# Weight tiles of a hybrid decoder layer handled in halves of 512 KB

## What was changed

Every tile is loaded, split and multiplied as two halves of 1024 columns, with one semaphore count per half. The raw ring has twelve halves (six tiles) where it had four tiles, each split part has six halves (three tiles) where it had four tiles, and the splits run two tiles ahead instead of three. The early tile and the 512-column pieces at the end are gone.

```diff
-RAW_N, PART_N, ACC_N = 4, 4, 3
-
-AHEAD = 3
-
-IN_PIECES = 3
+RAW_N, PART_N, ACC_N = 12, 6, 3
+HW = QW // 2
+
+AHEAD = 2
...
-        raw = sb("raw", [P, RAW_N, QW])
-        w_hi = sb("w_hi", [P, PART_N, QW], F32R)
-        w_lo = sb("w_lo", [P, PART_N, QW], F32R)
+        raw = sb("raw", [P, RAW_N, HW])
+        w_hi = sb("w_hi", [P, PART_N, HW], F32R)
+        w_lo = sb("w_lo", [P, PART_N, HW], F32R)
...
+        def half_of(i, col):
+            return 2 * i + col // HW
+
+        def raw_of(u):
+            return raw[:, u % RAW_N, :]
+
+        def hi_of(i, col, width):
+            return w_hi[:, half_of(i, col) % PART_N, col % HW:col % HW + width]
...
+        def raw_there(eng, u):
+            eng.wait_ge(raw_in[u % RAW_N], 16 * (u // RAW_N + 1))
+
+        def quarter_done(eng, i):
+            eng.wait_ge(mm_done, 2 * (i + 1))
...
-            for turn, i in enumerate(in_ring):
-                if i == ST.at_quarter["V", HA + 1, 0]:
-
-                    for slot in range(2):
-                        sp.wait_ge(st_out[slot], 16 * HA // 2)
-                    sp.wait_ge(levels_made, GLA_B)
-                    for m, cols in enumerate(PIECES):
-                        sp.dma_start(early[m], weights[EARLY, :, cols]).then_inc(early_in, 16)
-                if turn >= RAW_N:
-
-                    sp.wait_ge(lo_made, in_ring[turn - RAW_N] + 1)
-                if i < WHOLE:
-                    sp.dma_start(raw_of(i), weights[i]).then_inc(raw_in[turn % RAW_N], 16)
-                    continue
-                for m, cols in enumerate(PIECES):
-                    sp.dma_start(raw_of(i)[:, cols], weights[i, :, cols]).then_inc(last_in[4 * (i - WHOLE) + m], 16)
+            for u in range(2 * ST.n):
+                if u >= RAW_N:
+
+                    sp.wait_ge(lo_made, u - RAW_N + 1)
+                cols = slice(u % 2 * HW, u % 2 * HW + HW)
+                sp.dma_start(raw_of(u), weights[u // 2, :, cols]).then_inc(raw_in[u % RAW_N], 16)
...
                     for m in range(4):
-                        cols = slice(m * CW, (m + 1) * CW)
+                        col = m * CW
                         kt = 4 * q + m
                         sums = bank[0:2 * OWN, :]
-                        if i >= WHOLE:
-                            pe.wait_ge(last_lo, 4 * (i - WHOLE) + m + 1)
-                        pe.matmul(sums, x[:, kt, :], hi[:, cols], start=q == 0 and m == 0, stop=False)
-                        ins = pe.matmul(sums, x[:, kt, :], lo[:, cols], start=False, stop=last and m == 3)
-                ins.then_inc(mm_done, 1)
+                        if col % HW == 0:
+                            pe.wait_ge(lo_made, half_of(i, col) + 1)
+                        pe.matmul(sums, x[:, kt, :], hi_of(i, col, CW), start=q == 0 and m == 0, stop=False)
+                        ins = pe.matmul(sums, x[:, kt, :], lo_of(i, col, CW), start=False, stop=last and m == 3)
+                        if (col + CW) % HW == 0:
+                            ins.then_inc(mm_done, 1)
...
-                raw_there(act, i)
-                act.activation(w_hi[:, i % PART_N, :], raw_of(i), ACT.Copy).then_inc(hi_made, 1)
+                for u in (2 * i, 2 * i + 1):
+                    if u >= PART_N:
+                        act.wait_ge(mm_done, u - PART_N + 1)
+                    raw_there(act, u)
+                    act.activation(w_hi[:, u % PART_N, :], raw_of(u), ACT.Copy).then_inc(hi_made, 1)
...
-                dve.tensor_tensor(w_lo[:, i % PART_N, :], raw_of(i), w_hi[:, i % PART_N, :].bitcast(F32),
-                                  ALU.subtract).then_inc(lo_made, 1)
+                for u in (2 * i, 2 * i + 1):
+                    dve.wait_ge(hi_made, u + 1)
+                    dve.tensor_tensor(w_lo[:, u % PART_N, :], raw_of(u), w_hi[:, u % PART_N, :].bitcast(F32),
+                                      ALU.subtract).then_inc(lo_made, 1)
```

More of the change, by code:

```diff
@@ L374, in gated_merge_step @@
         hi_made, lo_made, mm_done = sem("hi_made"), sem("lo_made"), sem("mm_done")
-        last_in = [sem(f"last_in{n}") for n in range(4 * IN_PIECES)]
-        last_hi, last_lo, early_in = sem("last_hi"), sem("last_lo"), sem("early_in")
         acc_free = [sem(f"acc_free{n}") for n in range(ACC_N)]
@@ L457, in kv, with lo_of @@
             return k[:, :, PRE:T] if level == 0 else kver[:, level - 1, :, :]
[L460 to L475, removed]
+        def half_of(i, col):
[4 more added lines that the diff above has]
+            return w_hi[:, half_of(i, col) % PART_N, col % HW:col % HW + width]
+        def lo_of(i, col, width):
+            return w_lo[:, half_of(i, col) % PART_N, col % HW:col % HW + width]
+        def raw_there(eng, u):
+            eng.wait_ge(raw_in[u % RAW_N], 16 * (u // RAW_N + 1))
+        def quarter_done(eng, i):
+            eng.wait_ge(mm_done, 2 * (i + 1))
         @block.sync
@@ L636, in quarter @@
                 bank, last = acc[no], q == (FT if kind == "DN" else KT) // 4 - 1
-                if i < WHOLE:
-                    pe.wait_ge(lo_made, i + 1)
                 if use > 0 and (q == 0 or kind in "KV"):
                     pe.wait_ge(acc_free[no], use)
-                hi, lo = w_hi[:, i % PART_N, :], w_lo[:, i % PART_N, :]
                 if kind in "KV":
                     for kt in range(KT):
-                        cols = slice(kt * P, (kt + 1) * P)
+                        col = kt * P
+                        hi, lo = hi_of(i, col, P), lo_of(i, col, P)
                         sums = bank[:, 0:T]
-                        pe.matmul(sums, hi[:, cols], a_hi[:, kt, :], start=kt == 0, stop=False)
-                        pe.matmul(sums, hi[:, cols], a_lo[:, kt, :], start=False, stop=False)
-                        ins = pe.matmul(sums, lo[:, cols], a_hi[:, kt, :], start=False, stop=kt == KT - 1)
+                        if col % HW == 0:
+                            pe.wait_ge(lo_made, half_of(i, col) + 1)
+                        pe.matmul(sums, hi, a_hi[:, kt, :], start=kt == 0, stop=False)
+                        pe.matmul(sums, hi, a_lo[:, kt, :], start=False, stop=False)
+                        ins = pe.matmul(sums, lo, a_hi[:, kt, :], start=False, stop=kt == KT - 1)
+                        if (col + P) % HW == 0:
+                            ins.then_inc(mm_done, 1)
                 else:
@@ L806, in _ @@
                     ins.then_inc(rank_done, 1)
-                if c == 0:
-                    pe.wait_ge(hi_made, 1)
+                if c % 2 == 0:
+                    pe.wait_ge(hi_made, c // 2 + 1)
                 for kt in range(4 * c, 4 * c + 4):
-                    w = w_hi[:, 0, kt * P:(kt + 1) * P]
+                    w = hi_of(0, kt * P, P)
                     pe.matmul(acc[0][:, 0:T], w, a_hi[:, kt, :], start=kt == 0, stop=False)
@@ L815, in _ @@
             gate(0)
-            pe.wait_ge(lo_made, 1)
             for kt in range(KT):
-                ins = pe.matmul(acc[0][:, 0:T], w_lo[:, 0, kt * P:(kt + 1) * P], a_hi[:, kt, :], start=False,
-                                stop=kt == KT - 1)
-            ins.then_inc(mm_done, 1)
+                if kt * P % HW == 0:
+                    pe.wait_ge(lo_made, half_of(0, kt * P) + 1)
+                ins = pe.matmul(acc[0][:, 0:T], lo_of(0, kt * P, P), a_hi[:, kt, :], start=False, stop=kt == KT - 1)
+                if (kt + 1) * P % HW == 0:
+                    ins.then_inc(mm_done, 1)
             for i in range(ST.n + 3):
@@ L853, in split @@
             def split(i):
[L855 to L867, removed]
-                raw_there(act, i)
-                act.activation(w_hi[:, i % PART_N, :], raw_of(i), ACT.Copy).then_inc(hi_made, 1)
+                for u in (2 * i, 2 * i + 1):
[3 more added lines that the diff above has]
+                    act.activation(w_hi[:, u % PART_N, :], raw_of(u), ACT.Copy).then_inc(hi_made, 1)
             def keys(i, b, j):
-                act.wait_ge(mm_done, i + 1)
+                quarter_done(act, i)
                 no, _ = ST.bank["K", b, j]
```

## The program it belongs to

```python
h = _rmsnorm(x, norm_mix)
proj = h @ w_in                       # 2048 -> queries, keys, values, gates of both branches
o_a, s_a = _chunked_gated_linear_attention(qa, ka, va, log_ga, s_gla)
o_a = _rmsnorm(o_a, gla_norm) * silu(r_a)
o_b, s_b = _chunked_gated_linear_attention(qb, kb, ib, log_f, s_hg)
o_b = _rmsnorm(o_b, hg_norm) * silu(r_b)
merged = sigmoid(m_a) * (o_a @ w_branch_a) + sigmoid(m_b) * (o_b @ w_branch_b)
x = x + merged @ w_out
hid = square(relu(_rmsnorm(x, norm_mlp) @ w_up))      # 2048 -> 8192
x = x + hid @ w_down                                  # 8192 -> 2048
```

## Where the time went without the edit

| | before |
|---|---|
| times of 3 runs | 1204.22, 1260.58, 1281.77 us; median 1260.58 |
| span of the profiled execution, slowest core | 1213.6 us (cores 1202.6 to 1213.6) |
| TensorE matmul busy | 1041.7 us, 86% |
| VectorE busy | 895.0 us, 74% |
| ScalarE busy | 757.4 us, 62% |
| weight queue | 338.24 MB, 86.2% of 16 DMA engines |

### Its profile

One profiled execution on the slowest core, in us unless ns is written; L12 is line 12 of the kernel. 1 busy time (PEld: TensorE's weight loads), 2 busy tenths in 40 slices (PEclk: granted clock), 3 DMA queues, 4 the chain that ended last, 5 costly groups with the idle time before them and its releaser, 6 DMA issues.

```text
span 1213.6 us, 15537 instructions; the slowest of 8 cores (1202.6 to 1213.6 us)
## 1 busy us (share of the span) xinstructions
PE 1041.7 (86%) x6200; PEld 787.0 (65%) x6200; DVE 895.0 (74%) x867; ACT 757.4 (62%) x715; POOL 141.5 (12%) x170
## 2 busy tenths in 40 slices
PE   1899999999999998999999987687777777676776
PEld 0788787887788886888888855364444444344443
DVE  4787475855679588679679687787877778777776
ACT  3786565656665655665666566676666666656564
POOL 1651001210021121122112100000000000000000
PEclk9999999999999999999999999899999999988989
DMA  8489787977889888888888989999999999999995
GB/s 241 143 274 323 232 274 247 289 252 247 271 274 290 274 267 281 275 284 279 274 261 276 312 274 318 331 335 331 321 330 335 332 328 317 331 325 325 329 328 181
DMA packets 52023, 349.23 MB, mean 288 GB/s; under 512 B 6114, under 2 KB 6515, under 8 KB 11504
## 3 DMA queue, kind: packets, MB, share of 16 engines
q1 hardware_dynamic: 48960, 338.24, 86.2%
q0 software_dynamic: 2992, 10.01, 2.4%
HBM read 341.61 MB, written 6.62 MB: 287 GB/s over the span
## 4 chain that ended last, share of the span: by engine, by line
PE 45%; DMA 25%; DVE 15%; ACT 8%; issue 4%; POOL 3%; SPq 0%; DVEq 0%; ACTq 0%
DMA raw<-weights 24%; DVE w_lo L1078 11%; ACT w_hi L869 7%; PE acc L647 7%; PE acc L670 7%; PE acc L648 7%; PE acc L649 6%; PE acc L671 6%; PE outs L627 4%; PE scored L627 3%; PE sums L627 2%; DMA work<-x_t 1%; POOL tots L564 1%; POOL k L551 1%; POOL a_parts L416 1%
## 5 line engine op out<-in xcount | busy, mean ns | idle before, releaser
L1078 DVE TENSOR_TENSOR w_lo<-raw,w_hi 128x2048 fp32r<-128x2048 f32 x316 | 730.6, 2316 | 217.3 <-ACT w_hi L869 214.9
L869 ACT ACTIVATE w_hi<-raw 128x2048 fp32r<-128x2048 f32 x316 | 602.3, 1911 | 183.2 <-DMA raw<-weights 161.8
L647 PE MATMUL acc<-a_parts,w_hi 128*128 128x264 f32 x880 | 253.1, 288 | 5.9 <-DVE w_lo L1078 5.9
L648 PE MATMUL acc<-a_parts,w_hi 128*128 128x264 f32 x880 | 249.5, 284 | 0.0
L649 PE MATMUL acc<-a_parts,w_lo 128*128 128x264 f32 x880 | 249.1, 283 | 0.0
L670 PE MATMUL acc<-w_hi,own_h 128*80 128x512 f32 x416 | 170.0, 409 | 12.7 <-DVE w_lo L1078 10.8
L670 PE MATMUL acc<-w_hi,own_a 128*80 128x512 f32 x320 | 133.7, 418 | 50.0 <-DVE w_lo L1078 47.2
L647 PEld LDWEIGHTS acc<-a_parts,w_hi 128*128 128x128 f32 x880 | 165.8, 188 | 13.9 <-DVE w_lo L1078 8.2
L648 PEld LDWEIGHTS acc<-a_parts,w_hi 128*128 128x128 f32 x880 | 165.9, 189 | 0.8
L671 PE MATMUL acc<-w_lo,own_h 128*80 128x512 f32 x416 | 165.4, 398 | 0.0
L649 PEld LDWEIGHTS acc<-a_parts,w_lo 128*128 128x128 f32 x880 | 165.1, 188 | 0.0
(11 more groups left out here) (213 smaller groups left out, 982.9 us busy)
## 6 DMA issues: line engine op xcount, KB each, us to landing
raw<-weights SPq DMA_DIRECT2D x316, 1024.0 KB, 8.0
raw<-weights SPq DMA_DIRECT2D x12, 256.0 KB, 7.8
work<-x_t SPq DMA_DIRECT2D x4, 528.0 KB, 10.9
st<-state_gla POOLq DMA_DIRECT2D x4, 512.0 KB, 9.6
gla_prompt<-ps POOLq DMA_DIRECT2D x8, 256.0 KB, 4.8
gla_sample<-st POOLq DMA_DIRECT2D x4, 512.0 KB, 4.2
st<-state_hgrn POOLq DMA_DIRECT2D x4, 256.0 KB, 5.8
hgrn_prompt<-ps POOLq DMA_DIRECT2D x4, 256.0 KB, 7.0
```

The source lines that it names most:

```text
L647: pe.matmul(sums, hi[:, cols], a_hi[:, kt, :], start=kt == 0, stop=False)
L648: pe.matmul(sums, hi[:, cols], a_lo[:, kt, :], start=False, stop=False)
L869: act.activation(w_hi[:, i % PART_N, :], raw_of(i), ACT.Copy).then_inc(hi_made, 1)
L1078: dve.tensor_tensor(w_lo[:, i % PART_N, :], raw_of(i), w_hi[:, i % PART_N, :].bitcast(F32), ALU.subtract).then_inc(lo_made, 1)
```

## Timing with the edit

The kernel now needs 2.0% more time.

| | before | after |
|---|---|---|
| times, us | 1204.22, 1260.58, 1281.77, 1203.38 | 1228.93, 1228.72, 1230.41, 1231.2 |
| ratio to before, 95% interval | | 1.0204 [1.0164, 1.0243] |
| span of the profiled execution, slowest core | 1213.6 | 1227.1 (cores 1219.7 to 1227.1) |
| VectorE / ScalarE busy | 895.0 / 757.4 | 926.8 / 793.8 |
| idle of TensorE up to the first branch-B product, for `w_lo` (core 5) | 7.5 | 12.1 |

The kernel became slower by 2.04%, some 25 us on 1204; the interval lies wholly above 1 and reaches to both sides of 2%.

What follows compares the result with a forecast made beforehand. TensorE was taken to set the pace until about 700 us, the weight stream from about 720 us. From 1204 us, plus 8 and plus 3, less about 2 at start and end, made 1213 us, range 1197 to 1245.

Steps and rivals of the forecast that it cites:

- the two places on the path: First stretch, splits running two tiles ahead instead of three: plus 8 us; second stretch, memory rows of 4 KB: plus 3 us.
- the shorter run-ahead: First stretch: with splits two tiles ahead instead of three, a long VectorE stage sometimes shows through, plus 8 us.
- the smaller loads: Second stretch: memory rows shrink from 8 KB to 4 KB, taken as 0.5% of 500 us, plus 3 us.
- two tiles of the own-token kind: First stretch: the two tiles split ahead were taken to last TensorE only about 6.5 us.
- The fixed cost of twice the instructions: Second stretch: about 0.15 us more per tile on VectorE, 0.2 on ScalarE; VectorE at about 81%, off the path.
- The buffering: Raw and split rings: called equal, the longer ring giving back what the lost early tile costs.
- Start and end: Kernel's start and end: about 2 us gained from the half-size first wait and the vanished small pieces.
- The other side: Whole kernel: 1196 us if three-tile slack was never used and finer release of raw halves fills the stream's last per cent.

## Afterwards

### Why the prediction was wrong in size

The prediction was 1213 us, 9 us over the 1204 of before, with slower by over 2% at 0.22. Measured were 25 us, a ratio of 1.0204. The direction and the two places on the path were right. The cost was too small in both: in the first stretch it counted the shorter run-ahead alone and put the halves themselves at nothing, and in the second it took the smaller loads as almost free.

**The main cause, stated outright: in the first 700 us, where TensorE sets the pace, splitting two tiles ahead instead of three, and in halves, lets other engines' stages show through as waits of TensorE; that stretch took 717.2 us instead of 698.1 on one chip, 19.1 us. With four-tile rings and the splits three tiles ahead again instead of two, it took 706.6 us instead of 715.2, so the distance is worth 8.6 us, and the halves cost about as much again by themselves (706.6 against 698.1 us, profiled on two chips). The rest, 9.3 us of the second stretch, comes from loading the weights in 512 KB pieces with rows of 4 KB: with whole-tile loads put back alone, on another chip, that stretch took 500.9 us instead of 509.6, as against 500.3 before, and the time fell from 1.0208 to 1.0122 of that of the kernel before beside it.**

**The first stretch: said 8 us, measured 19.** The step "a long VectorE stage now shows through sometimes: plus 8 us" was the right mechanism, and close in size for what it names: 8.6 us by the pair of kernels above. What failed is that it was the only term. With halves and three tiles ahead the stretch still took 706.6 us against the 698.1 of before. Between the changed kernel and the one before on one chip the traces show:

- TensorE's idle time for split weights rose from 6.9 to 12.0 us. What counts is the distance in program order: with halves and four-tile rings that idle time was 11.9 us two tiles ahead and 0.3 us three ahead, and slots for four split tiles did not help while the distance was two. The largest single wait is at a gate stage of VectorE. It can be read in the changed kernel's timeline (start and duration in us, engine, line, operation, tiles):

```profile
67.55 2.40 DVE L1050 TENSOR_TENSOR w_lo<-raw,w_hi 128x1024 fp32r<-128x1024 f32 x2 [0.48 <-ACT w_hi L852]
75.21 1.26 DVE L1286 SCALAR_TENSOR_TENSOR g_all<-g_all,v_tok 128x1056 f32<-128x1056 f32 x1 [5.26 <-ACT v_tok L973]
...
79.26 2.36 DVE L1050 TENSOR_TENSOR w_lo<-raw,w_hi 128x1024 fp32r<-128x1024 f32 x2
...
80.64 0.36 PE L636 MATMUL acc<-a_parts,w_hi 128*128 128x264 f32 x1 [2.87 <-DVE w_lo L1050]
```

  VectorE ends a split at 69.95, waits 5.26 us for ScalarE, works through the stage, and splits the next tile only at 79.26. TensorE's two tiles, one of 48 matmuls and one of 8, lasted it from 69.87 to 77.77, and it waited 2.87 us. The kernel before has the same stage there and no wait of TensorE. The 6.5 us that the prediction gave two tiles of the own-token kind were read too long: it added up the durations of matmuls, which overlap. Each lasts 0.39 us, but they start 0.23 us apart:

```profile
75.78 0.39 PE L661 MATMUL acc<-w_hi,own_h 128*80 128x512 f32 x1
76.01 0.39 PE L662 MATMUL acc<-w_lo,own_h 128*80 128x512 f32 x1
```

  Such a tile is 1.9 us of TensorE and two are 3.7; one of 48 matmuls is 5.9. So that 8 us came near 8.6 is partly luck.
- A wait of 4.9 us in four places, 1.2 us each, for GpSimd's scaled keys. It stands in every kernel that splits in halves and in none that splits whole tiles (0.0 us), whatever the depth. That GpSimd might be held up stood nowhere in the prediction.
- Clock. In the changed kernel, core 0, the stretch with the third wait for GpSimd and the one behind it read as follows (the granted clock is the third number from the end; 1.00 is 2.4 GHz):

```profile
602.00:606.00 4.00, 2.79 (x15) 1.57 (x14) 3.19 (x4) 1.89 (x4) 3.11 (x4) 1.00 0.93 197
606.00:610.00 4.00, 4.00 (x24) 4.00 (x24) 2.36 (x2) 2.18 (x4) 0.00 (x0) 0.66 1.00 352
```

  TensorE was busy 2.79 of 4 us, and in the next 4 us the mean grant was 0.66: the clock had fallen to 1.2 GHz for a part of them. Summed over the first stretch, time at 1.2 GHz cost 8.5 us in the changed kernel and 1.7 before (half of the time at the lower level, median of cores). So 9 us more of waits came with 6.8 us more at the lower clock. In the changed kernel that loss goes with the waits for GpSimd and not with those for split tiles: over the eight cores 19 of the 37 falls begin within 4 us behind a wait for GpSimd and none within 4 us behind a wait of over 0.3 us for a split tile, and with three tiles ahead it stayed at 8.5 us. (With whole tiles split two ahead, where the waits for split tiles come to 25.6 us, 14 of 26 falls follow one of those.) The other 18 stand behind no such wait, and what brings them is open.
- These sum to 5.1 + 4.8 + 6.8 = 16.7, less 0.9 for waits for scores that vanished; about 3 of the 19.1 us are not attributed, which is no more than two profiles of the changed kernel differ by in this stretch (714.4 and 717.2 us). How much of the halves' own part comes from the subtractions and how much from the loads is open too: whole tiles with half-tile loads, in a four-tile ring, lost 8 us in the first stretch, while in the changed kernel, with its six-tile ring, whole-tile loads gave only 0.8 us back there.

**The smaller loads: said 3 us, measured about 9.** The step failed where a row of the first 20 us was taken as proof: activations with rows of 4.2 KB at 328 GB/s and a DMA share of 1.00. Whole weight tiles with rows of 8 KB were on the way in the same 10 us and made up 179 of the 328 GB/s, the activations 75, so the row did not show small rows alone; in the changed kernel the same stretch moved 297 GB/s at 0.98. On one chip the steady stream is 334 GB/s with 1 MB loads and 328 with 512 KB loads, the share being 1.00 in both, that is 1.7% on some 500 us, or 8.5 us. That the loads make it, and not the smaller splits, is shown by the changed kernel with whole-tile loads: 336 GB/s. Rows and loads were halved together, and which of the two matters was not tested. The ring seems to matter too: half-tile loads ran at 312 GB/s in the kernel before with its four raw tiles (1.0388 of its time) and at 324 in the changed kernel cut down to four, two tiles ahead (1.0324), against 328 with its six (1.0208). These streams come from three chips, and one kernel's stream differed by 5 GB/s between chips, so it is the ratios that carry this. The prediction took the six raw tiles as a buffer only. The Trainium skill, page "DMA: Bandwidth & Descriptors", section "Bandwidth", has the rule to batch DMAs to at least 1 MiB; the trace agrees in direction, with 334 against 328 GB/s here.

**The fixed cost of twice the instructions: right for the second stretch.** The split halves were put at about 1230 and 1060 ns and measured 1238 and 1058; VectorE at 81% in the second stretch, measured 82 us of 100. It is off the path there, as said: with whole-tile loads the second stretch of the changed kernel is as long as before. For the first stretch the prediction had no such argument, and there two short subtractions in place of one long one brought the waits for GpSimd.

**The buffering: right in sum.** The early tile and the small last pieces are worth 0.3% (1.0029 with both taken out of the kernel before), and in the changed kernel with whole-tile loads the second stretch is not longer (500.9 against 500.3 us), so the longer ring seems to make up for them; the ring was not varied alone.

**Start and end, said 2 us gained: not seen.** On one chip the first main matmuls start at the same time within 0.2 us, and the time behind the last matmul is 5.3 us in both. The gain at the start would have needed the half-tile wait to be the last one there; TensorE waits 14.4 us for GpSimd, which writes the split activations (`a_parts`).

**The other side** (faster, through a last per cent of stream) did not happen: the stream was at a share of 1.00 already, and the finer release filled nothing; and the slack of three tiles was used, as the 8.6 us show.

### What to carry to other kernels

How far an in-order engine works ahead is to be counted in time of the consumer, against the longest stage between two of its pieces, waits in it included: two tiles that lasted TensorE 7.9 us did not cover 9.3 us from one split to the next, with a wait of 5.3 us in them. A tile's time is to be taken from the distance between the starts of its matmuls (0.23 us), not from the sum of their durations (0.39 us each). Finer pieces halved the waits for split tiles (25.6 to 12.0 us, both two tiles ahead), but they also closed the gap in which a slower engine got its turn (1.35 to 0.5 us). Loads can stay large while the work on them is made finer: split and multiplied in halves but loaded whole, the changed kernel got 0.9% of its 2.1% back.

### What the runs showed of the hardware that was not expected

- GpSimd's two copies (128x128 and 128x32) take 0.28 and 0.20 us alone and 1.27 and 1.20 us when VectorE is in a subtraction of two SBUF tiles: each ends just after the subtraction that it met, at 408.77 and 409.92 us (the subtractions at 408.62 and 409.85). VectorE's two half subtractions there took 2.56 us instead of 2.34. The Trainium skill, page "SBUF — State Buffer", section "Who interferes with whom", states that a VectorE instruction with two SBUF inputs contends with a GpSimd instruction that reads SBUF, and that the second to issue is blocked until the first is done; the trace agrees.
- The rate of a saturated stream differs with the size of the loads: 334 GB/s (1 MB loads, four tiles) against 328 (512 KB, six) on one chip, 336 (1 MB, six) against 312 (512 KB, four, splits whole) on another, and 324 (512 KB, four, splits in halves) on a third, all at a DMA share of 0.99 to 1.00. So a share of 1.00 does not say that the engines move what they could.
- Half-tile loads in the kernel before also spread the cores apart (spans of 1233.9 to 1267.1 us, before again 1196.1 to 1208.9). The two that lost most streamed 299 and 300 GB/s, the others 311 to 314; why was not looked into.
